# Experts ranked by their token count on the chip, each loaded once, with float32 weights used as they land

### What does this kernel compute?

```python
def hier_moe(h, router_g, router_g_b, router_e, router_e_b, w_gate, w_up, w_down):
    # h: 256 tokens x 1024; w_gate, w_up (4, 8, 1024, 256); w_down (4, 8, 256, 1024), all float32
    ...
    top_v, top_i = lax.top_k(e_sel, TOP_K_INNER)
    top_w = jax.nn.softmax(top_v, axis=-1) * p_group
    ...
    for gi in range(N_EXPERT_GROUPS):
        hid = jax.nn.silu(jnp.einsum('td,edf->tef', xt, w_gate[gi])) * jnp.einsum('td,edf->tef', xt, w_up[gi])
        hid = hid * gates[:, gi, :, None].astype(hid.dtype)
        out = out + jnp.einsum('tef,efd->td', hid, w_down[gi]).astype(f32)
```

### What does the change do?

The groups are no longer gathered as such. VectorE counts the tokens of each of the 32 experts by a running sum, ranks the experts by their counts, and writes three times the expert's number for each rank to `pick`; the DMA-issuing engine reads the row of each load from `pick`. Rank 0 is always expert 0, so its row is known ahead. Ranks 0 to 3 (D) run on all 256 tokens, in two units of 128 hidden columns; ranks 4 to 7 (F) on up to 128 gathered tokens; ranks 8 to 15 (B) two in a job, on up to 64 tokens each; ranks 16 to 31 (Q) four in a job, on up to 32 each. In a job of two or four, each expert has its own strip of output columns of TensorE. All weights are used in fp32 where they landed, with no `high` and no `low`, and the gathered tokens are kept in fp32. There are eight slots: the ring's four, and four over the buffers `wh` and `wl`, which the layers on either side use for their split weights. The loads of the next layer go behind the last of the expert loads, and its first two blocks are split (`prep`) after the last step of the experts. The diff is cut to the jobs, the loads, TensorE's work and the ranking.

```diff
+MOE_JOBS = ["D0", "Q0", "B0", "F0", "D1", "Q1", "B1", "F1", "D2", "Q2", "B2", "F2", "D3", "B3", "F3", "Q3"]
+MOE_BATCHES = "QBF"
+MOE_FIRST = {"D": (0, 1), "F": (4, 1), "B": (8, 2), "Q": (16, 4)}
+
+
+def moe_ranks(job):
+    first, n = MOE_FIRST[job[0]]
+    return [first + n * int(job[1]) + j for j in range(n)]
+
+
+MOE_UNITS = []
+for _job in MOE_JOBS:
+    MOE_UNITS += [(_job, 0), (_job, 1)] if _job[0] == "D" else [(_job, None)]
+MOE_SPARSE = [u for u, (_, f) in enumerate(MOE_UNITS) if f is None]
+MOE_NTH = {u: n for n, u in enumerate(MOE_SPARSE)}
+MOE_BATCH_AT = {MOE_UNITS.index((b + "0", None)): n for n, b in enumerate(MOE_BATCHES)}
...
+    for u, part in ((0, 0), (0, 1), (1, 0), (1, 1)):
+        up(u, part)
+    down(0)
+    for u in range(1, len(MOE_UNITS)):
+        dense = MOE_UNITS[u][1] is not None
+        for part in range(2):
+            if u + 1 < len(MOE_UNITS):
+                up(u + 1, part)
+            if part == (0 if dense else 1):
+                down(u)
+    return loads, step, n
...
+        MSLOT = [ring[:, s_, :] for s_ in range(RING)] + [under[:, BLK * s_:BLK * s_ + BLK] for s_ in range(2 * PREP)]
...
+            def expert_loads(i, before):
+                for n, (job, part, j) in enumerate(MOE_LOADS):
+                    s = n % MOE_SLOTS
+                    if n >= MOE_SLOTS:
+                        sp.wait_ge(m_step, MOE_STEPS * i + moe_last(MOE_LOADS[n - MOE_SLOTS]))
+                    elif s < RING:
+                        let_go(max(m for m in range(before) if m % RING == s))
+                    else:
+                        sp.wait_ge(tile_ready["lo"], LAST_READ[("rwo", "dilo")[i]][1])
+                    row, r = MOE_ROW[i] + part, moe_ranks(job)[j]
+                    if r == 1 or n == 3:
+                        front(sp, "dve", i, "pick")
+                    if r:
+                        row = row + nc.values_load(pick[0:1, r:r + 1], engines=[mybir.EngineType.SP], min_val=0, max_val=3 * EXPERTS - 3,
+                                                   skip_runtime_bounds_check_because="three times the number of an expert, one of 32")
+                    sp.dma_start(MSLOT[s], d["stream"][bass.ds(row, 1)].rearrange("a p n -> (a p) n")).then_inc(m_landed[s], 16)
...
-                def up(e, part):
-                    b, g = b_up(e) + part, e // INNER
-                    w = [s_.rearrange("p (k n) -> p k n", k=4) for s_ in SLOT[b % 3]]
-                    h = [a[:, 4 * part:4 * part + 4, g * P:(g + 1) * P] for a in (XTh, XTl)]
-                    t = claim("up", JOBS * i + e) if part == 0 else tile("up", JOBS * i + e)
-                    for k in range(4):
-                        if e == 0:
-                            pe.wait_ge(w_ready, WN[Q0[name] + b])
-                        elif k % 2 == 0:
-                            pe.wait_ge(low_up, 4 * (JOBS - 1) * i + 4 * (e - 1) + 2 * part + k // 2 + 1)
-                        for n, (a, c) in enumerate(((0, 0), (0, 1), (1, 0))):
-                            last = mm(t, h[a][:, k, :], w[c][:, k, :], start=part == 0 and k == 0 and n == 0, stop=part == 1 and k == 3 and n == 2)
-                        if k % 2:
-                            last.then_inc(half_used, 1)
...
+                def up(u, ks):
+                    job, f = MOE_UNITS[u]
+                    t = ps[:, u % 2, :]
+                    if ks[0] == 0 and u - 2 in MOE_NTH:
+                        pe.wait_ge(ev("m_pT"), len(MOE_SPARSE) * i + MOE_NTH[u - 2] + 1)
+                    for k in ks:
+                        part = k // 4
+                        if k % 4 == 0 and not f:
+                            moe_landed(pe, i, job, part)
+                        W = [moe_weights(job, part, j, 4) for j in range(len(moe_ranks(job)))]
+                        if f is None:
+                            if k == 0:
+                                pe.wait_ge(ev("m_xa"), 12 * i + 4 * moe_sparse(u)[0] + 4)
+                                pe.wait_ge(ev("m_xd"), 15 * i + 5 * moe_sparse(u)[0] + 5)
+                            b, at = moe_sparse(u)
+                            for j, a in enumerate(strips(job)):
+                                last = mm(t[a, :], XT[:, b, k, at + a.start:at + a.stop], W[j][:, k % 4, :], start=k == 0, stop=k == C - 1,
+                                          skip_group_check=True)
+                        else:
+                            for h in (0, 1):
+                                last = mm(t[:, S * h:S * h + S], W[0][:, k % 4, S * h + P * f:S * h + P * f + P], hf[:, k, :],
+                                          start=k == 0 and h == 0, stop=k == C - 1, skip_group_check=True)
+                        if k % 4 == 3:
+                            last.then_inc(m_step, 1)
+
+                def flip(u):
+                    b, at = moe_sparse(u)
+                    pe.wait_ge(ev("m_hid"), len(MOE_UNITS) * i + u + 1)
+                    t, T = ps[:, u % 2, :], MT[u % 2]
+                    for h in range(2):
+                        nc.tensor.transpose(t[:, h * P:(h + 1) * P], T[:, h * P:(h + 1) * P], ident)
+                    for tt in range(2):
+                        last = nc.tensor.transpose(t[:, S + tt * P:S + (tt + 1) * P], Pm[b][:, tt, at:at + P].bitcast(F32), ident)
+                    last.then_inc(ev("m_flip"), 1)
+
+                def down(u):
+                    job, f = MOE_UNITS[u]
+                    W = [moe_weights(job, 2, j, 2) for j in range(len(moe_ranks(job)))]
+                    if f is None:
+                        pe.wait_ge(ev("m_hT"), len(MOE_SPARSE) * i + MOE_NTH[u] + 1)
+                    else:
+                        pe.wait_ge(ev("m_hid"), len(MOE_UNITS) * i + u + 1)
+                    if not f:
+                        moe_landed(pe, i, job, 2)
+                    if f is None:
                         for n in range(2):
-                            for j, (a, c) in enumerate(((0, 0), (0, 1), (1, 0))):
-                                last = mm(t[n], h[a][:, f, :], w[c][:, f, 512 * n:512 * n + 512], start=e % INNER == 0 and f == 0 and j == 0,
-                                          stop=e % INNER == INNER - 1 and f == 1 and j == 2)
-                            if e == JOBS - 1 and f == 1:
-                                last.then_inc(half_used, 1)
-                        if e < JOBS - 1:
-                            last.then_inc(half_used, 1)
-
...
+                def scatter(u):
+                    pe.wait_ge(ev("m_pT"), len(MOE_SPARSE) * i + MOE_NTH[u] + 1)
+                    y_gone(u)
+                    for c in range(C):
                         o = tile("hi", HI[name] + c // 2)[:, (c % 2) * S:(c % 2 + 1) * S]
                         for a in (Yh, Yl):
-                            last = mm(o, a[:, c * P:(c + 1) * P], PT[:, g, :], start=False, stop=False, skip_group_check=True)
-                        if g == GROUPS and c % 2:
+                            last = mm(o, a[:, c * P:(c + 1) * P], PT[u % 2], start=False, stop=False, skip_group_check=True)
+                        if u == MOE_SPARSE[-1] and c % 2:
...
+                def gather(b):
+                    front(pe, "dve", i, f"places{b}")
+                    for k in range(C):
+                        if b == 0:
+                            wait_part(name, k)
+                        if k >= 2 and k % 2 == 0:
+                            pe.wait_ge(ev("m_xa"), 12 * i + 4 * b + k // 2)
+                        elif k >= 2:
+                            pe.wait_ge(ev("m_xd"), 15 * i + 5 * b + k // 2)
+                        for n, (tt, h) in enumerate(((0, 0), (0, 1), (1, 0), (1, 1))):
+                            last = mm(ps[:, 2 + k % 2, :], XKt[h][:, tt, k * P:(k + 1) * P], Pm[b][:, tt, :], start=n == 0, stop=n == 3)
+                        last.then_inc(ev("m_gathered"), 1)
+                    pe.wait_ge(ev("m_xa"), 12 * i + 4 * b + 4)
+                    for n in range(4):
+                        job = MOE_BATCHES[b] + str(n)
+                        for r, a in zip(moe_ranks(job), strips(job)):
+                            for tt in range(2):
+                                last = mm(ps[a, 2, n:n + 1], Pm[b][:, tt, P * n + a.start:P * n + a.stop].bitcast(F32), GRANK[:, tt, r:r + 1],
+                                          start=tt == 0, stop=tt == 1, skip_group_check=True)
+                    last.then_inc(ev("m_gathered"), 1)
+
...
+                front(pe, "act", i, "grow1")
+                gather(0)
+                cleared(name)
+                down(0)
+                owed = None
+                for u in range(1, len(MOE_UNITS)):
+                    if u + 1 < len(MOE_UNITS):
+                        if u + 1 in MOE_BATCH_AT and MOE_BATCH_AT[u + 1]:
+                            if owed is not None:
+                                y_gone(owed)
+                            gather(MOE_BATCH_AT[u + 1])
+                        up(u + 1, range(0, 4))
```

(284 more changed lines are left out.)

289 lines of the change are left out of this document (63 added, 226 removed).

### What does the profiler show before the change?

The page is one execution under the profiler, slowest core; times in us unless marked ns, Lnnn a source line. Parts: engine busy times, 40 slices in busy tenths (PEclk is TensorE's granted clock), DMA queues, the critical chain, the costliest instruction groups (busy, mean ns, idle before and its releaser), DMA issues.

```text
span 2848.8 us, 53119 instructions
## 1 busy us (share of the span) xinstructions
PE 2734.0 (96%) x22063; PEld 2412.7 (85%) x22063; DVE 2090.0 (73%) x2612; ACT 1622.6 (57%) x2240; POOL 167.8 (6%) x173
## 2 busy tenths in 40 slices
PE   7999989999999999999999999999999989999999
PEld 5877778788778999877887889999999879988998
DVE  5878866999985656589999776666666766667665
ACT  3466543888883444478888564445544434445443
POOL 0043320000000111000000000000000200000000
PEclk9999989999999999999999999999999999999999
DMA  8602123899985646189999514554455435543453
GB/s 340 230 3 77 62 76 144 324 355 354 355 339 192 237 151 234 47 301 355 356 355 351 206 68 148 180 190 148 149 189 181 161 110 177 190 154 129 163 189 121
DMA packets 82100, 576.24 MB, mean 202 GB/s; under 512 B 9570, under 2 KB 12770, under 8 KB 13026
## 3 DMA queue, kind: packets, MB, share of 16 engines
q1 hardware_dynamic: 80736, 563.47, 53.6%
q10 hardware_dynamic: 1154, 9.79, 0.8%
HBM read 568.68 MB, written 1.05 MB: 200 GB/s over the span
## 4 chain that ended last, share of the span: by engine, by line
PE 81%; DVE 12%; ACT 3%; issue 2%; DMA 1%; POOL 0%; DVEq 0%; SPq 0%; ACTq 0%; PEldq 0%
PE ps L1416 14%; PE ps L1338 13%; PE ps L1293 8%; PE ps L1437 7%; PE ps L882 5%; PE ps L883 5%; PE ps L884 5%; PE ps L1294 4%; DVE wl L2296 3%; DVE arena L2296 2%; DVE arena L2302 2%; DMA ring<-in_stream 1%; PE ps L1536 1%; DVE under L2296 1%; DVE hx L2296 1%
## 5 line engine op out<-in xcount | busy, mean ns | idle before, releaser
L2296 DVE TENSOR_TENSOR wl<-ring,wh 128x1024 fp32r<-128x1024 f32 (+1 forms) x560 | 940.7, 1700 | 356.9 <-ACT wh L1679 337.6
L1679 ACT ACTIVATE wh<-ring 128x1024 fp32r<-128x1024 f32 (+1 forms) x560 | 789.5, 1432 | 464.8 <-PE ps L1294 209.8
L1293 PE MATMUL ps<-hx,wh 128*128 128x512 f32 x1024 | 362.5, 396 | 1.3 <-DVE wl L2296 1.3
L882 PE MATMUL ps<-hx,wh 128*128 128x256 f32 x1072 | 309.1, 288 | 13.4 <-DVE hx L2296 6.9
L883 PE MATMUL ps<-hx,wl 128*128 128x256 f32 x1072 | 305.2, 285 | 0.0
L884 PE MATMUL ps<-hx,wh 128*128 128x256 f32 x1072 | 305.0, 284 | 0.0
L1679 ACT ACTIVATE arena<-ps 128x512 f32<-128x512 f32 (+3 forms) x239 | 128.3, 551 | 290.4 <-PE ps L884 154.0
L1338 PE MATMUL ps<-hidh,wh 128*128 128x256 f32 x1024 | 290.4, 284 | 1.0 <-DVE hidl L2296 1.0
L1338 PE MATMUL ps<-hidl,wh 128*128 128x256 f32 x1024 | 289.8, 283 | 0.0
L1338 PE MATMUL ps<-hidh,wl 128*128 128x256 f32 x1024 | 289.7, 283 | 0.0
L1294 PE MATMUL ps<-hx,wl 128*128 128x256 f32 x1024 | 287.1, 280 | 0.0
(11 more groups left out here) (302 smaller groups left out, 5459.5 us busy)
## 6 DMA issues: line engine op xcount, KB each, us to landing
ring<-in_stream SPq DMA_DIRECT2D x532, 1024.0 KB, 5.0
arena<-in_wcmp ACTq DMA_DIRECT2D x2, 2048.0 KB, 9.8
arena<-arena SPq DMA_DIRECT2D x48, 71.0 KB, 4.1
arena<-in_lora ACTq DMA_DIRECT2D x1, 2048.0 KB, 11.4
arena<-in_atm ACTq DMA_DIRECT2D x1, 1762.0 KB, 10.2
x<-in_xT SPq DMA_DIRECT2D x1, 1024.0 KB, 5.0
out<-x SPq DMA_DIRECT2D x1, 1024.0 KB, 3.8
arena<-in_rwm ACTq DMA_DIRECT2D x1, 736.0 KB, 13.7
```

Source lines behind the costliest of these rows:

```text
L882: mm(out, w[0], h[0], start=first, stop=False)
L1293: mm(o.rearrange("p (a s) -> p a s", a=2), w[0], hx[:, :, k, :], start=k == 0, stop=False, skip_group_check=True)
L1679: return nc.scalar.activation(out, in_, ACT.Copy)
L2296: return v.tensor_tensor(out, a, b, op)
```

### What were the times without the change?

| | |
|---|---|
| time, median of 3 runs | 2851.22 us |
| profiled execution: its span | 2848.8 us |
| TensorE busy | 2734.0 us (96%) |
| VectorE busy | 2090.0 us (73%) |
| ScalarE busy | 1622.6 us (57%) |
| bytes over DMA queue q1 | 563.47 MB, 53.6% of 16 engines' span |
| chain that ended last, by engine | PE 81%, DVE 12%, ACT 3%, issue 2%, DMA 1% |

### What was expected?

Loads were taken to bind the expert layers: `pick` 20 us after routing, about 272 us for 93 blocks, perhaps 8 for buffering, 10 at the end; some 150 us less over two layers, so 2700 us, between 2650 and 2765.

### What happened to the run time?

The kernel now needs 3.6% less time.

The changed kernel takes 2747.90 us (median of 4 runs, 2743.11 to 2750.07), against 2851.11 us for the kernel before; the ratio is 0.9635, with a 95% interval of 0.9619 to 0.9651. It is faster by 103 us, where 150 were forecast; the time lies inside the range, near its upper end.

What follows compares the result with a forecast made beforehand.

Steps and rivals of the forecast that it cites:

- a turn of one dense, four-expert, two-expert and one-expert job: Expert layers, TensorE: D, Q, B and F cost about 22 + 12.4 + 12.4 + 10.9 us, with 7 for flips and scatters: 65 us.
- a set of strips at 1.03 us: TensorE in multi-expert jobs: four 32-column strips of 512 columns end together in some 1.03 us, so strips run at once.
- The rival, strips one after another: Expert layers: strips run in sequence, a turn costs 106 us, a layer 440, end near 2980 us; slower given 0.05.
- So the loads bind: Expert layers: loads, starting in earnest once `pick` is there, set the time; 93 blocks from 1211 us take about 272 us.
- Uneven buffering adds perhaps 8: Expert loads of a layer: uneven buffering adds perhaps 8 us to the about 272 us of 93 blocks.
- where 20 were allowed: Before the expert loads: `pick` is there an estimated 20 us after routing ended at 1191 us.
- 272 of transfers: Expert loads of a layer: 93 blocks from 1211 us take about 272 us.
- where 10 were: End of an expert layer: the last four-expert down, copies and scatter take 10 us.
- an end at 1501 instead of 1575 us: Expert layer: ends near 1501 us where about 1575 was expected before, saving about 75 to 80 us a layer.
- The two splits behind the last step of the experts: After the experts' last step: the next layer's two splits, now behind it, give back 3 us.

### Why was the prediction right, and where a term was mis-sized?

**What made the kernel faster: right.** The kernel before was bound by TensorE in its expert layers, 8.64 us a job and 40 jobs. The change visits each of 32 experts once, so eight jobs and 24 blocks of each layer are gone. The kernel before with just those eight jobs left out of each layer, so that tokens beyond 128 of a group get no expert, takes 2708.4 us instead of 2852.2; dropping them is worth 144 us, more than the 103 us that the whole change gained. The rest of the change (fp32 weights used as they land, ranking, strips, eight slots) gave about 40 us of that back, though it made TensorE's work smaller: TensorE was busy 2734.0 us before, 2593.7 without the eight jobs and 2546.0 in the changed kernel, where it stands still for longer. ScalarE and VectorE lost over 500 us of work each, but TensorE had waited for them only a few us in a layer, so little could come of that by itself.

**TensorE's work: right in kind, the number in part by luck.** The forecast summed a turn of one dense, four-expert, two-expert and one-expert job to 65 us, with strips running at once. TensorE was busy 64 us in a turn, and four strips of 512 columns took 0.89 us together. But the forecast put a set of strips at 1.03 us (the row that it read says 1.07), some 3 us a turn too much, and had no term for products at half the clock, 3.9 us in one turn; at the full clock the work of a turn was about 61 us. The rival, strips one after another, with the end near 2980 us, did not happen. With the products ordered strip by strip instead of alternating, a half of a four-expert job rose from 3.57 to 8.79 us and the kernel from 2747.9 to 2814.5 us: still faster than before, because each strip started when the one ahead of it was half done, though the products on one strip followed one another, 0.86 us each. The Trainium skill, *TensorEngine Tiling (Array Packing)*, section Key Properties, says that tiles work independently and can load weights and multiply in parallel; the 0.89 us for four agree, beside 0.91 us for one fp32 product over the full width.

**"So the loads bind": wrong, for a rate that was not a limit.** The forecast divided the 96 blocks of a layer by the 355 GB/s of the kernel before and let that set the layer's time. There the load queue waited in every job for VectorE to release a slot, 348 us in all in the first expert layer, while TensorE was busy for 98.6% of it, so 355 was what a full TensorE asked for. In the changed kernel, loads that nothing held back went at 424 to 432 GB/s for several us and at 411 over 52 us. At 425, the 24 blocks of a turn (25.2 MB) need 59 us, less than TensorE's 64. The Trainium skill, *DMA: Bandwidth & Descriptors*, section Where 436 GB/s comes from, gives 435 GB/s for the ports into SBUF and about 358 for HBM's share of a core, and holds that the second binds loads from HBM, beside a measured 425 that it calls near the first. The rates of this case lie near the first too, so here the measurement decides against the second.

**"Uneven buffering adds perhaps 8": the mis-sized term.** The forecast allowed 8 us a layer for loads that come unevenly through eight slots. TensorE waited 38.3 us for loads in the first layer, and started the products behind each long wait at 1.2 GHz: in that turn 2.6 us and 5.2 us at a granted clock of 0.50, which cost half of that, 3.9 us. Over the first layer the products behind six such waits took 13.0 us longer than the same products elsewhere. A four-expert job needs twelve blocks and there are eight slots, so part of its loads can start only when TensorE has finished with earlier ones; then TensorE waits for the transfer. In the other jobs the slots are full, and the loads wait for TensorE. A turn of 78 us thus held 64.6 us of products and about 59 us of transfers, neither of them full. With twelve slots, and as many blocks, products and register reads, the waits fell to 10.2 us, the loss to the half clock to 5.3, and the kernel to 2676.1 us, 72 us less: 28.1 and 7.7 us a layer are the 36 that were measured. (The four new slots lie where gathered tokens were kept, so the two- and one-expert jobs of that kernel multiply the tokens of the four-expert jobs.) That shows the slots as the cause, not the transfer rate and not the issue of a load. It also shows the order of sizes: 36 us a layer against the 8 that were allowed.

From the end of routing to the end of the experts' work the forecast had 310 us, and the first layer took 335. The numbers of the experts to load (`pick`) were there 10 us after routing, where 20 were allowed; from there to the landing of the last expert block it took about 316 us, where 280 were forecast, 272 of transfers and the 8; what was left took 9, where 10 were. So the miss of some 48 us in two layers lies in the middle stretch: 272 was too much for the transfers, 229 us at 425 GB/s, and 8 too little for the waiting. The two errors went against each other, and it is in part luck that the time still came inside the range. Two slips in the sum are small: 93 blocks at 355 GB/s take 275 us, not 272, and an end at 1501 instead of 1575 us saves 74 us a layer, not 75 to 80. The two splits behind the last step of the experts made VectorE 1.6 us late for the next step in the first layer, where 1.5 were allowed.

Still open: whether another order of loads or jobs would take the waits away within eight slots. It was not tried. With twelve slots, two waits of about 5 us at the four-expert `down` remained.

### What carries over to other kernels?

Before work is made cheaper, see how much of it is there twice: here leaving out the repeated jobs alone was worth more than the whole rewrite (144 us against 103), if only by leaving out the tokens beyond 128 of a group. When two resources are each just below full, the sum of either is only a lower bound: compare the largest single demand (twelve blocks) with the buffers (eight), and expect the two to take turns at waiting when it does not fit. A transfer rate read while another engine holds the slots is a demand, not a limit.

### What did the runs show of the hardware?

Loads of 1 MB blocks from HBM ran at 411 GB/s over 52 us (DMA share 0.99), and at 424 to 432 in stretches of 2.6 to 6.3 us, where the kernel before showed 355 GB/s at a DMA share of 0.94: the busy share did not tell how much faster the loads could go. After TensorE had stood still for 5.4 and for 6.3 us, its granted clock was 0.50 for the next 2.6 and 5.2 us. Four fp32 strips of 32 columns, each with 512 columns of its own moving, took 0.89 us when they alternated; with four products in a row on each strip, 16 took 8.79 us, 0.86 us a product on a strip and each strip starting 1.74 us after the one before it; with two in a row, as in `down`, they took 3.68 us, hardly more than the 3.62 of alternating.
